# The order of the products inside a weight unit of a two-layer hybrid decoder step

## The chip, the cores and the metric

The kernel runs on 1 core of one Trainium2 chip. The metric is the device time of one execution in microseconds (us), of which three were measured for the kernel before; one more was taken with the profiler.

## The reference, cut to what matters

Two decoder layers work on 264 tokens at once: 256 of a prompt and 8 single samples. Every matrix of a layer is multiplied with all 264 of them.

```
for l in range(DEPTH):                            # DEPTH = 2
    h = rms_norm(x, norm_g[l])
    z = h @ w_in[l]                               # 2048 -> 14*512 + 8 + 4*2048
    y_ret, y_gdn, y_sc, y_pool = four mixers on parts of z     # each 512 wide
    proj = einsum('btnc,ncd->btnd', stack(y), w_branch[l])     # 4 x (512 -> 2048)
    merged = sum_n sigmoid(merge_logits)[n] * proj[n]
    x = x + merged @ w_out[l]                     # 2048 -> 2048
y = rms_norm(x, final_norm_g)
```

Everything is float32. The large products are made out of three faster ones: with w = w_high + w_low and a = a_high + a_low, the kernel computes w_high a_high + w_high a_low + w_low a_high and drops the fourth term.

## The kernel before

**The stream.** All large weights pass through the chip once, as 1216 units of 256 KB (608 in a layer). A unit is 128 partitions x 512 columns, that is four weight tiles of 128x128 (`UK = 4`). It passes four stations, each with a ring of four slots (`RING = 4`):

- SyncE issues the transfer of a unit into `raw` as soon as VectorE has finished the unit that lay in that slot (`reload`, L391 on).
- ScalarE writes the high part: `whi = copy(raw)`, rounded to float32r, L619. It waits for the transfer and for TensorE to have used the unit four places back (`unit_used`). It counts `hi_ready`.
- VectorE writes the low part: `wlo = raw - whi`, L988. It waits for `hi_ready` and counts `lo_ready` (which begins at 4).
- TensorE makes twelve products of 264 columns each, three for each of the four weight tiles, all summed into one PSUM bank of `acc` (L1612 to L1614), and counts `unit_used` with the last one.

So each unit gives TensorE twelve pairs of a weight load (LDWEIGHTS, row name PEld) and a product (MATMUL, row name PE). A wait before a product sits on its weight load.

**The order of the work.** The stages of a layer are written one after the other: G (gated-delta inputs, 64 units), R (retention inputs, 64), S (short convolution, 64), P (pooling, 32), M (merge gates and branch products, 240), X (the last branch, 80), O (output projection, 64). G, X and O are hardware loops on TensorE, the others are written out. Between units ScalarE and VectorE do all the other work of the layer (reading banks out, convolutions, norms, states), in an order fixed by hand: their programs call `split(a, b)` for units a to b-1 between pieces of that work. TensorE's program likewise puts small products (rows `side<-...`) between units. Each engine takes its instructions in program order, so a piece of other work in front of a `split` delays that unit.

**Around the change.** `product` issues the twelve matmuls; `unit`, made by `streamer`, waits and calls it. `blocks`, `merge_units` and stage P call `unit`; at the first unit of a sum they first wait for the bank (`bank_free`), and where the activations are new also for those (`xlo_ready`, `hlo_ready`, `mlo_ready`).

## Time and profile before

| | |
|---|---|
| three runs | 1926.74, 1929.48, 1931.14 us; median 1929.48 |
| the profiled execution, its own time | 1929.79 us |
| its span, first to last instruction | 1927.7 us (2.1 us of the time lie around it) |
| busy: PE, PEld, DVE, ACT, POOL | 1897.2, 1871.8, 1309.9, 1054.4, 147.6 us |
| mean granted TensorE clock | 0.994 |
| transfers | 356.39 MB, 185 GB/s, DMA engines 55 to 75% busy |

Engine names in rows: PE is TensorE's matmul, PEld its weight load, DVE is VectorE, ACT is ScalarE, POOL is GpSimd. The end of a matmul is modelled and consecutive ones overlap, so PE counts as busy during short stalls; how long a product really takes is read from the distance of two starts. A row `a <- b` says that a was released by b. `<- issue` marks idle time for which the profile shows no releaser.

### The profile page before, as it was taken

The numbers are of one execution on the slowest core, as the hardware profiler recorded it, in microseconds if no ns is written. First come the engines' busy times: TensorE is split into PE (matmuls) and PEld (weight loads), VectorE is DVE, ScalarE is ACT, GpSimd is POOL, SyncE is SP. The second block draws the span as 40 slices with busy tenths as digits, with TensorE's granted clock in tenths as the row PEclk, the third lists the DMA queues.
The fourth block names the chain that finished last, engine by engine and source line by source line (L and its number), as shares of the span: only waits on it lengthen the run. The fifth ranks groups of instructions, "written<-read, shape, count | busy, mean of one in ns | idle before, by whom it ended". The sixth has DMA issues, their size and how long they took to land.

```text
span 1927.7 us, 47925 instructions
## 1 busy us (share of the span) xinstructions
PE 1897.2 (98%) x16728; PEld 1871.8 (97%) x16728; DVE 1309.9 (68%) x2478; ACT 1054.4 (55%) x1970; POOL 147.6 (8%) x270
## 2 busy tenths in 40 slices
PE   9999999999999999999999999999999999999996
PEld 8999999999999999999999999999999999999996
DVE  7887677666665665667688776676665665666666
ACT  6556567544555554545555565664455555555554
POOL 1121110001000000000011111110100000000000
PEclk9999999999999999999999999999999999999998
DMA  7655666556666666666566566755566766666554
GB/s 241 188 162 176 215 197 186 185 149 183 197 202 183 189 176 184 176 184 175 183 188 179 171 175 208 223 176 159 173 195 185 205 187 179 178 179 185 179 181 159
DMA packets 186469, 356.39 MB, mean 185 GB/s; under 512 B 21136, under 2 KB 21616, under 8 KB 186320
## 3 DMA queue, kind: packets, MB, share of 16 engines
q1 hardware_dynamic: 178128, 326.04, 56.7%
q0 software_dynamic: 8192, 28.26, 4.6%
q8 instruction: 106, 1.74, 0.4%
q14 instruction: 43, 0.35, 0.1%
HBM read 341.59 MB, written 12.62 MB: 184 GB/s over the span
## 4 chain that ended last, share of the span: by engine, by line
PE 87%; DVE 5%; DMA 3%; ACT 3%; issue 1%; SPq 0%; DVEq 0%; ACTq 0%; POOLq 0%
PE acc L1612 28%; PE acc L1613 27%; PE acc L1614 27%; DMA raw<-w_stream 2%; DVE wlo L988 2%; ACT whi L619 1%; DVE wide L1011 1%; PE side L1673 0%; DVE share L1069 0%; DMA x<-x_in 0%; DVE state L1249 0%; PE side L1851 0%; PE side L1883 0%; DVE share L1331 0%; DMA share<-vrow_out 0%
## 5 line engine op out<-in xcount | busy, mean ns | idle before, releaser
L988 DVE TENSOR_TENSOR wlo<-raw,whi 128x512 fp32r<-128x512 f32 x1219 | 831.8, 695 | 477.1 <-ACT whi L619 467.6
L619 ACT ACTIVATE whi<-raw 128x512 fp32r<-128x512 f32 x1219 | 754.8, 629 | 643.4 <-PE acc L1614 492.9
L1612 PE MATMUL acc<-act_hi,whi 128*128 128x264 f32 x3328 | 961.2, 289 | 5.5 <-DVE wlo L988 4.7
L1614 PE MATMUL acc<-act_hi,wlo 128*128 128x264 f32 x3328 | 944.1, 284 | 0.0
L1613 PE MATMUL acc<-act_lo,whi 128*128 128x264 f32 x3328 | 943.6, 284 | 0.0
L1612 PEld LDWEIGHTS acc<-act_hi,whi 128*128 128x128 f32 x3328 | 627.8, 189 | 13.5 <-DVE wlo L988 7.9
L1613 PEld LDWEIGHTS acc<-act_lo,whi 128*128 128x128 f32 x3328 | 628.6, 189 | 0.8
L1614 PEld LDWEIGHTS acc<-act_hi,wlo 128*128 128x128 f32 x3328 | 625.4, 188 | 0.0
L1612 PE MATMUL acc<-y_hi,whi 128*128 128x264 f32 x1536 | 439.5, 286 | 1.1 <-DVE wlo L988 1.0
L1613 PE MATMUL acc<-y_lo,whi 128*128 128x264 f32 x1536 | 435.9, 284 | 0.0
L1614 PE MATMUL acc<-y_hi,wlo 128*128 128x264 f32 x1536 | 434.9, 283 | 0.0
L1612 PEld LDWEIGHTS acc<-y_hi,whi 128*128 128x128 f32 x1536 | 289.4, 188 | 3.3 <-issue 2.7
L1613 PEld LDWEIGHTS acc<-y_lo,whi 128*128 128x128 f32 x1536 | 289.5, 189 | 0.3
L1614 PEld LDWEIGHTS acc<-y_hi,wlo 128*128 128x128 f32 x1536 | 288.4, 188 | 0.0
L1372 DVE TENSOR_TENSOR share<-share,acc 128x264 f32<-128x264 f32 x96 | 41.1, 428 | 18.0 <-ACT share L847 10.4
L1374 DVE TENSOR_TENSOR wide<-wide,share 128x264 f32<-128x264 f32 (+1 forms) x96 | 41.6, 433 | 6.2 <-DVE share L1372 2.4
L629 ACT ACTIVATE share<-x 128x264 f32 x32 | 13.6, 425 | 50.0 <-DVEq L1595 50.0
L1069 DVE SCALAR_TENSOR_TENSOR share<-share,par 128x288 f32<-128x288 f32 x72 | 37.4, 520 | 2.0 <-DVE share L1063 1.1
L847 ACT ACTIVATE share<-acc 128x264 f32<-128x264 f32 x96 | 36.2, 377 | 0.2
L995 DVE TENSOR_TENSOR osq<-osq,share 128x264 f32<-128x264 f32 x32 | 13.9, 434 | 23.5 <-ACT share L629 23.5
L1180 DVE RECIPROCAL share<-share 128x264 f32<-128x264 f32 x16 | 28.8, 1797 | 0.0
L561 POOL DMA_DIRECT2D drow_out<-drow x8 | 4.2, 527 | 311.1 <-ACT drow L857 311.1
(285 smaller groups left out, 1093.4 us busy)
## 6 DMA issues: line engine op xcount, KB each, us to landing
raw<-w_stream SPq DMA_DIRECT2D x1220, 256.0 KB, 2.8
state<-ret_in POOLq DMA_DIRECT2D x8, 512.0 KB, 5.3
share<-vrow_out POOLq DMA_DIRECT2D x8, 512.0 KB, 6.5
s_ret<-state POOLq DMA_DIRECT2D x8, 512.0 KB, 4.5
state<-gdn_in POOLq DMA_DIRECT2D x8, 512.0 KB, 5.5
share<-drow_out POOLq DMA_DIRECT2D x8, 512.0 KB, 4.9
s_gdn<-state POOLq DMA_DIRECT2D x8, 512.0 KB, 4.8
x<-x_in SPq DMA_DIRECT2D x4, 528.0 KB, 7.0
```

Source lines behind the costliest of these rows:

```text
L619: sc.activation(whi[:, s, :], raw[:, s, :], ACT.Copy).then_inc(hi_ready, 1)
L847: sc.activation(msig[:, p, :], acc[2 * p][:, 0:N], ACT.Sigmoid).then_inc(bank_free[2 * p], 1)
L988: ve.tensor_tensor(wlo[:, s, :], raw[:, s, :], whi[:, s, :].bitcast(F32), ALU.subtract).then_inc(lo_ready, 1)
L995: ve.tensor_tensor(sq_sum[:, :], sq_sum[:, :], squares[:, buf, :], ALU.add).then_inc(sq_added, 1)
L1011: return ve.scalar_tensor_tensor(out=tile_of(wide, k), in0=tile_of(x, k), scalar=col(par, Q_NG + n * KT + k), in1=rstd[:, :], op0=ALU.mult ...
L1069: ve.scalar_tensor_tensor(out=gconv[:, j, :], in0=gext[:, j, k:k + GC], scalar=col(par, Q_GCW + (it * 3 + j) * GW + k), in1=gconv[:, j, :] ...
L1180: ve.reciprocal(rn2[:, j, :], rn2[:, j, :]).then_inc(grn_step, 1)
L1372: ve.tensor_tensor(mprod[:, p, :], msig[:, p, :], acc[2 * p + 1][:, 0:N], ALU.mult).then_inc(bank_free[2 * p + 1], 1)
L1374: ve.tensor_tensor(dst, dst, mprod[:, p, :], ALU.add).then_inc(merged_ready, 1)
L1612: mm(acc[bank][:, 0:N], w_h, hi[:, k0 + k, :], start=first and k == 0, stop=False)
L1613: mm(acc[bank][:, 0:N], w_h, lo[:, k0 + k, :], start=False, stop=False)
L1614: op = mm(acc[bank][:, 0:N], w_l, hi[:, k0 + k, :], start=False, stop=last and k == UK - 1)
```

## The change

TensorE alone is changed. `product` becomes two functions. Within a unit the eight products with the high weights of all four tiles are issued first, behind a wait for `hi_ready`; then come the four products with the low weights, behind the wait for `lo_ready` that used to stand in front of the whole unit. The twelve products, their operands, the bank and the count `unit_used` at the end are the same; the sum in the bank is made in another order.

```diff
-            def product(bank, slot, hi, lo, k0, first, last):
+            def high_products(bank, slot, hi, lo, k0, first):
                 for k in range(UK):
-                    w_h, w_l = whi[:, slot, k * P:(k + 1) * P], wlo[:, slot, k * P:(k + 1) * P]
+                    w_h = whi[:, slot, k * P:(k + 1) * P]
                     mm(acc[bank][:, 0:N], w_h, hi[:, k0 + k, :], start=first and k == 0, stop=False)
                     mm(acc[bank][:, 0:N], w_h, lo[:, k0 + k, :], start=False, stop=False)
-                    op = mm(acc[bank][:, 0:N], w_l, hi[:, k0 + k, :], start=False, stop=last and k == UK - 1)
+
+            def low_products(bank, slot, hi, k0, last):
+                for k in range(UK):
+                    op = mm(acc[bank][:, 0:N], wlo[:, slot, k * P:(k + 1) * P], hi[:, k0 + k, :], start=False,
+                            stop=last and k == UK - 1)
                 op.then_inc(unit_used, 1)
...
                 def unit(j, bank, hi, lo, k0, first, last):
+                    pe.wait_ge(hi_ready, ub + j + 1)
+                    high_products(bank, j % RING, hi, lo, k0, first)
                     pe.wait_ge(lo_ready, ub + j + 1 + RING)
-                    product(bank, j % RING, hi, lo, k0, first, last)
+                    low_products(bank, j % RING, hi, k0, last)
                 return unit
```

TensorE's program, before, at the first unit of stage P (written out; `bank_free0` frees the bank, `plw_loaded` is a small table):

```order
L1612 MATMUL acc<-act_hi,whi 128x264 [waits lo_ready,bank_free0,plw_loaded]
L1613 MATMUL acc<-act_lo,whi 128x264
L1614 MATMUL acc<-act_hi,wlo 128x264
L1612 MATMUL acc<-act_hi,whi 128x264
L1613 MATMUL acc<-act_lo,whi 128x264
L1614 MATMUL acc<-act_hi,wlo 128x264
```

The same place of the changed kernel, to the next unit's start:

```order
L1612 MATMUL acc<-act_hi,whi 128x264 [waits hi_ready,bank_free0,plw_loaded]
L1613 MATMUL acc<-act_lo,whi 128x264
L1612 MATMUL acc<-act_hi,whi 128x264
L1613 MATMUL acc<-act_lo,whi 128x264
L1612 MATMUL acc<-act_hi,whi 128x264
L1613 MATMUL acc<-act_lo,whi 128x264
L1612 MATMUL acc<-act_hi,whi 128x264
L1613 MATMUL acc<-act_lo,whi 128x264
L1618 MATMUL acc<-act_hi,wlo 128x264 [waits lo_ready]
L1618 MATMUL acc<-act_hi,wlo 128x264 x3
L1612 MATMUL acc<-act_hi,whi 128x264 [waits hi_ready]
```

The wait for the low part moved eight products back, and one for the high part stands where it was. In the loop of stage O a register instruction computes the value of each wait (`mlo_ready`: the new activations). Before, there was one in a unit:

```order
L1621 REGISTER_ALU [waits mlo_ready]
L1612 MATMUL acc<-y_hi,whi 128x264 [waits lo_ready]
L1613 MATMUL acc<-y_lo,whi 128x264
L1614 MATMUL acc<-y_hi,wlo 128x264
L1612 MATMUL acc<-y_hi,whi 128x264
```

In the changed kernel there are two, the second in the middle of the unit:

```order
L1626 REGISTER_ALU [waits mlo_ready]
L1612 MATMUL acc<-y_hi,whi 128x264 [waits hi_ready]
L1613 MATMUL acc<-y_lo,whi 128x264
L1612 MATMUL acc<-y_hi,whi 128x264
L1613 MATMUL acc<-y_lo,whi 128x264
L1612 MATMUL acc<-y_hi,whi 128x264
L1613 MATMUL acc<-y_lo,whi 128x264
L1612 MATMUL acc<-y_hi,whi 128x264
L1613 MATMUL acc<-y_lo,whi 128x264
L1628 REGISTER_ALU
L1618 MATMUL acc<-y_hi,wlo 128x264 [waits lo_ready]
L1618 MATMUL acc<-y_hi,wlo 128x264 x3
```

The instructions of the other engines stand as before.

## Rows read from the trace of the kernel before

**Rows 1.** The page: span, busy time of each engine, two groups of products.

```profile
span 1927.7 us, 47925 instructions
...
PE 1897.2 (98%) x16728; PEld 1871.8 (97%) x16728; DVE 1309.9 (68%) x2478; ACT 1054.4 (55%) x1970; POOL 147.6 (8%) x270
...
L1612 PE MATMUL acc<-act_hi,whi 128*128 128x264 f32 x3328 | 961.2, 289 | 5.5 <-DVE wlo L988 4.7
L1614 PE MATMUL acc<-act_hi,wlo 128*128 128x264 f32 x3328 | 944.1, 284 | 0.0
```

**Rows 2.** Who waited for whom: us in total, times, longest us.

```profile
ACT whi L619 <- PE acc L1614: 492.9, 655, 5.8
...
PEld acc L1612 <- DVE wlo L988: 7.9, 22, 1.4
...
PEld acc L1612 <- issue: 4.8, 11, 1.2
```

**Rows 3.** Stretches: length, then busy us of PE, PEld, DVE, ACT, POOL; clock, DMA.

```profile
1314.00:1342.00 28.00, 25.12 (x187) 24.44 (x185) 13.35 (x34) 13.84 (x26) 0.91 (x1) 0.88 0.48 143
1850.00:1900.00 50.00, 50.00 (x417) 50.00 (x415) 34.07 (x61) 26.51 (x51) 0.00 (x0) 1.00 0.58 179
```

**Rows 4.** Timeline of PE across a unit's start: start us, us, instruction.

```profile
401.23 0.28 PE L1614 MATMUL acc<-y_hi,wlo 128*128 128x264 f32 x1
401.35 0.29 PE L1612 MATMUL acc<-act_hi,whi 128*128 128x264 f32 x1
```

**Rows 5.** Timeline of all engines at 329 us.

```profile
327.66 1.13 ACT L619 ACTIVATE whi<-raw 128x512 fp32r<-128x512 f32 x2
328.31 0.69 DVE L988 TENSOR_TENSOR wlo<-raw,whi 128x512 fp32r<-128x512 f32 x1 [2.38 <-ACT whi L619]
...
329.06 0.39 PE L1612 MATMUL acc<-act_hi,whi 128*128 128x264 f32 x1 [1.14 <-DVE wlo L988]
...
329.29 0.29 PE L1613 MATMUL acc<-act_lo,whi 128*128 128x264 f32 x1
```

**Rows 6.** Timeline of ScalarE, 24 to 37 us.

```profile
26.98 0.63 ACT L619 ACTIVATE whi<-raw 128x512 fp32r<-128x512 f32 x1 [1.37 <-DMA raw<-w_stream]
...
32.83 0.63 ACT L619 ACTIVATE whi<-raw 128x512 fp32r<-128x512 f32 x1 [0.89 <-DMA raw<-w_stream]
...
34.77 0.43 ACT L633 ACTIVATE share<-share 128x264 f32<-128x264 f32 x1
```

**Rows 7.** Timeline of VectorE, the same stretch.

```profile
35.29 0.42 DVE L1055 TENSOR_TENSOR share<-acc,share 128x256 f32<-128x256 f32 x1
```

**Rows 8.** Timeline of the weight loads (PEld), opening: idle before, releaser in brackets.

```profile
28.64 0.19 PEld L1612 LDWEIGHTS acc<-act_hi,whi 128*128 128x128 f32 x1 [0.24 <-DVE wlo L988]
...
53.64 0.19 PEld L1612 LDWEIGHTS acc<-act_hi,whi 128*128 128x128 f32 x1 [0.30 <-DVE wlo L988]
```

**Rows 9.** The same for 110 to 114 us.

```profile
110.20 0.19 PEld L1612 LDWEIGHTS acc<-y_hi,whi 128*128 128x128 f32 x1 [1.19 <-issue]
...
113.41 0.19 PEld L1612 LDWEIGHTS acc<-y_hi,whi 128*128 128x128 f32 x1 [0.23 <-issue]
```

**Rows 10.** Timeline of VectorE, 109 to 114 us.

```profile
111.04 1.31 DVE L1043 TENSOR_TENSOR y_lo<-wide,y_hi 128x528 fp32r<-128x528 f32 x2
```

**Rows 11.** Timeline of the weight loads: five later stalls.

```profile
335.72 0.19 PEld L1612 LDWEIGHTS acc<-act_hi,whi 128*128 128x128 f32 x1 [0.32 <-DVE wlo L988]
...
353.87 0.19 PEld L1612 LDWEIGHTS acc<-act_hi,whi 128*128 128x128 f32 x1 [0.22 <-DVE wlo L988]
...
366.33 0.19 PEld L1612 LDWEIGHTS acc<-act_hi,whi 128*128 128x128 f32 x1 [0.33 <-DVE wlo L988]
...
980.56 0.19 PEld L1612 LDWEIGHTS acc<-act_hi,whi 128*128 128x128 f32 x1 [0.31 <-DVE wlo L988]
...
1312.84 0.19 PEld L1612 LDWEIGHTS acc<-act_hi,whi 128*128 128x128 f32 x1 [0.42 <-DVE wlo L988]
```

**Rows 12.** Timeline of ScalarE at 334 us.

```profile
334.33 1.14 ACT L619 ACTIVATE whi<-raw 128x512 fp32r<-128x512 f32 x2
```

## The prediction

> **What bounds the kernel now.** I read the page first, then the waits, then the stretches, then single stalls. On the page TensorE is busy for 98% of the span and every other engine for at most 68% [rows 1]. The list of waits says the same from the other side: ScalarE, which feeds the stream, waits 492.9 us in all for TensorE to give slots back [rows 2]. So the kernel is bound by TensorE's products, and only what TensorE itself loses can be won. How fast it goes when it doesn't wait is read from a stretch deep in a stage: 417 products in 50 us, 0.120 us each, at full clock [rows 3]. A unit of twelve takes 1.45 us; 1216 units make about 1763 us, and the rest of the span is small products, head, tail and stalls. The change touches neither the number nor the length of the products.
>
> What it can touch is the time in which a unit's first weight load waits. These loads waited 7.9 us in 22 cases for VectorE's low part, and 4.8 us in 11 cases with no releaser named [rows 2]; the two I show of the latter, at 110 and 113 us [rows 9], end where VectorE finishes a low part, so I count them in. Together 12.7 us: a small reserve, 0.66% of the time.
>
> **What one stall costs.** Take the unit at 329.06 us [rows 5]. ScalarE writes the high parts of two units from 327.66 us on, 1.13 us for both, so the first is there at about 328.28. VectorE's low part is there at 328.31 + 0.69 = 329.00, and the product starts 0.06 us after that. The next product follows only after 0.23 us instead of 0.12: a stall costs a restart of about 0.11 us beside its idle time. In the changed kernel this unit starts at 328.28 + 0.06 = 328.34, its eight high products take 8 x 0.12 = 0.97 us, and the low part has been there long before they end. The gain is 329.06 - 328.34 = 0.72 us. Two general bounds follow: a late low part alone costs nothing up to 0.97 us; and where the high part is late too, the gain is only what lies between the two parts, VectorE's 0.69 us and a little.
>
> **Part 1, the wait that moves.** I go through the places in order and ask each time what has been won when the place is left. Times of other places shift with TensorE where ScalarE and VectorE wait for it, and stand still where they wait for a transfer.
>
> Opening, to 31 us: several stalls, but ScalarE waits for transfers here (1.37 us before the row at 26.98), so what is won earlier is swallowed at each next transfer. What counts is the last one. Its high part is there at 26.98 + 0.63 = 27.61, so the unit can start at 27.67 instead of 28.64 [rows 6, 8]. Gain 0.97 us.
>
> 31 to 54 us: VectorE works without a pause from 35.29 on, and that start hangs on ScalarE's root at 34.77, behind a unit whose transfer was late at 32.83 [rows 6, 7]. It doesn't come earlier. TensorE, 0.97 us ahead, meets the same low parts: the stall that ended at 53.64 [rows 8] is met behind the eight high products, and exactly the lead it brings is absorbed by them. The lead stays 0.97 us; nothing is added.
>
> 107 to 114 us, start of stage R: idle 1.19 and 0.23 us [rows 9]. At the first, the low products can begin where the whole unit began (110.20), so the unit ends 0.97 us earlier. At the second the unit also needs `y_lo` of its activations, finished at 111.04 + 1.31 = 112.35 [rows 10]; about 0.15 us later, at 112.50, it may start instead of at 113.41. Gain 0.91 us.
>
> Stage P of the first layer: 0.72 us at 329 as above. At 335.72 the high part is there at 334.33 + 0.63 = 334.96 [rows 11, 12], so the unit may start 0.70 us earlier: this is the same lead, not a second one. At 353.87 and 366.33 VectorE is late with windows and sums while the high parts are early, so the whole stall goes, idle time less the 0.05 us of a normal distance, plus the restart: 0.22 - 0.05 + 0.11 = 0.28 and 0.33 + 0.06 = 0.39 [rows 11]. Together 1.39 us.
>
> Second layer: two stalls near 980, the larger with 0.31 us [rows 11]; twice 0.37 at most, I take 0.7. Stage P repeats the first layer: 0.72 + 0.28, and the last, 0.42 + 0.06 = 0.48 [rows 11], so 1.48 us.
>
> Sum: 0.97 + 0.91 + 1.39 + 0.7 + 1.48 = 5.45, say 5.5 us.
>
> **Part 2, the wait that is added.** Each unit now has two waits on weight loads, and in the loops of stages G, X and O a register instruction more. Queued behind the new wait are the four low products and all after them; ScalarE waits for these through `unit_used`, which still comes with the last product. What does a wait cost that is already fulfilled? Across the unit start at 401.35, which has one, the distance is 0.12 us as inside a unit [rows 4], and the loop of stage O, with a wait and a register instruction in each unit, runs at 0.120 us a product [rows 3]. That gives nothing. The upper bound: the group of products that carries the waits is 961.2 - 944.1 = 17.1 us longer than its neighbour without them, on 3328 / 4 = 832 units [rows 1]. If all of that were the wait itself, and not stalls and restarts, it were 0.021 us a unit, 25 us on 1216. I take zero, since the direct rows show it, and keep the upper bound for a rival. The low part is needed 0.97 us later than before, so the new wait is almost always fulfilled on arrival.
>
> **Part 3, the other order.** The two products with one high weight tile stand together before and after; each product has its own weight load before and after. Cost nothing. Slots come free with the last product as before, so ScalarE, VectorE and SyncE see nothing but the shift. The transfers are issued by `lo_ready`, which doesn't wait for TensorE's middle.
>
> Against the profiled execution: 1929.79 - 5.5 = 1924.3 us. That execution lies 0.3 us above the median of the runs, 1929.48; against the median I forecast **1924.0 us**, 0.28% less. About 0.2% (3.9 us) is what a measurement can tell from no change.
>
> **The rivals.**
>
> *The lead is given back.* TensorE comes earlier to places where it waits for something else, and part of the sum is lost there: before the products of gated-delta chunks (1314 to 1342 us it is busy 25.12 of 28 us [rows 3]), or at transfers. For it: in the opening exactly that happens. Against it: most of those chains begin with a product of TensorE, so they come earlier too. If only the stage P stalls count, the gain is 1.39 + 1.48 = 2.9 us: 1926.6 us, no change that can be told. Chance 0.27.
>
> *More is won.* ScalarE and VectorE get slots sooner, and stalls that I counted as swallowed vanish. With all 12.7 us and 33 restarts of 0.11 us it would be 16 us, 1913; a share of that, 9 us, gives 1920.5. Against it: high parts in the opening hang on transfers. Chance 0.07.
>
> *The added wait costs.* The place is the first low product of each unit. Its weight load must run beside the product before it; if the wait holds it up by a few ns even when fulfilled, that is paid 1216 times. With the upper bound, 25 us less 5.5: 1949; with a third of it, 8 us, 1932. It turns the sign above 5.5 / 1216 = 0.0045 us a unit. Against it stand the two rows at 0.12. Chance 0.09, with the clock's share below.
>
> The Trainium skill, "TensorE: Matmul & The Clock Gate", section "LDWEIGHTS (loading the stationary operand)", puts a load of 128 columns at columns / 1.2 GHz, an estimate of 107 ns; the restart in the trace, 0.11 us, looks like one such load left uncovered. By that rule, if the middle wait uncovered the load in every unit, 1216 x 0.107 = 130 us would be added, about 2054 us. The trace speaks against it, since the same wait at a unit's start uncovers nothing when fulfilled; I give it 0.01 of the 0.09.
>
> *The clock.* Between 1314 and 1342 us the granted clock is 0.88: 28 x 0.12 = 3.4 us are lost at the half level, 1.2 GHz, after TensorE had stood idle [rows 3]. A shifted program may catch more or less of that, some 2 us either way. This widens the range and moves no case.
>
> **How the numbers follow.** My forecast, a gain of 4 to 8 us, has 0.57. Faster by over 0.2% holds it and the larger gain: 0.64. Within 0.2%: 0.27. Slower: 0.09. The forecast's case reaches from 1921.5 to 1925.6; the range takes in the lead given back and the clock above, and a larger gain below: 1919 to 1930. Left out are the costly wait and what lies beyond 10 us of gain.
>
> **What would show it right or wrong.** Right: weight loads of L1612 no longer wait for VectorE, the few stalls left are for ScalarE's high part; the new L1618 loads wait less than 1 us in all; units still take 1.45 us in the middle of stages; the first product after 329 us begins about 2.6 us earlier than before. Wrong: if the distance before the first L1618 product is over 0.125 us throughout, the added wait costs; if the start of layer two is as late as before, the lead was given back.

## The result, and the profile after

The change makes the kernel slower: 1936.21 us (median of 7 runs, 1932.83 to 1938.55) against 1927.87 us (7 runs, 1924.80 to 1931.32) of the kernel before beside it. The ratio is 1.0041, with a 95% interval of 1.0027 to 1.0055. The forecast was 1924.0 us, with a range of 1919 to 1930, so the time lies outside it, and on the wrong side of the kernel before. The profiled execution took 1937.99 us.

The page of the changed kernel, to be held against [rows 1] (lines 1612 and 1613 are now the high products, 1618 the low ones):

```profile
span 1935.9 us, 48103 instructions
...
PE 1906.7 (98%) x16728; PEld 1882.6 (97%) x16728; DVE 1309.8 (68%) x2478; ACT 1053.2 (54%) x1970; POOL 146.6 (8%) x270
...
L1612 PE MATMUL acc<-act_hi,whi 128*128 128x264 f32 x3328 | 859.6, 288 | 3.9 <-ACT whi L619 3.5
...
L1618 PE MATMUL acc<-act_hi,wlo 128*128 128x264 f32 x3328 | 539.9, 284 | 0.0
L1618 PEld LDWEIGHTS acc<-act_hi,wlo 128*128 128x128 f32 x3328 | 459.9, 188 | 0.3 <-DVE wlo L988 0.2
```

The span is 8.2 us longer than before, and PE is busy for 9.5 us more, though it makes the same 16728 products. VectorE's busy time is unchanged and ScalarE's 1.2 us less. So most of the loss is no new wait: TensorE works longer on the same products. The waits, to be held against [rows 2]:

```profile
ACT whi L619 <- PE acc L1618: 487.6, 641, 5.5
...
PEld acc L1612 <- issue: 4.5, 14, 0.7
PEld acc L1612 <- ACT whi L619: 4.5, 8, 1.2
...
PEld acc L1618 <- DVE wlo L988: 0.5, 2, 0.2
```

No first product waits for VectorE's low part any more (before 7.9 us in 22 cases); the two rows for L1612 here sum to 9.0 us, where the two of before made 12.7 us. The waits at the new place, L1618, are two with 0.5 us in all. Here the change does what its mechanism promised.

The pace shows where the loss is. Of the changed kernel, first a stretch of 200 us in the second layer's stages M and X, then the stretch of [rows 3] in stage O; below them the long stretch of the kernel before (columns as in [rows 3]):

```profile
1600.00:1800.00 200.00, 200.00 (x1645) 199.93 (x1644) 121.69 (x206) 101.69 (x185) 0.54 (x1) 1.00 0.62 178
1850.00:1900.00 50.00, 50.00 (x413) 50.00 (x413) 34.04 (x61) 27.56 (x53) 0.00 (x0) 1.00 0.60 179
```

```profile
1600.00:1800.00 200.00, 200.00 (x1654) 199.93 (x1654) 122.47 (x206) 102.10 (x187) 0.54 (x1) 1.00 0.62 179
```

At full clock, with PE never idle, 200 us hold 1645 products where they held 1654. That is 121.6 ns for one against 120.9 ns. A count in a short stretch is coarse, since products that overlap its edges count too: the 417 in 50 us of [rows 3] gave 0.120 us and hid the tenths that decide here.

To measure it without edges I take, from the start times of the trace, all units in which no two starts lie more than 145 ns apart and whose predecessor is a stream product too (1045 of 1216 before, 1056 after), and add their twelve distances. I call the mean **the undisturbed unit**: 1451.0 ns before, 1460.7 ns after. All unit times below are worked out in this way. The 9.7 ns on 1216 units make 11.8 us. The distances, in ns, for three consecutive units at 1881 us of each kernel (each number is the distance in front of that product, the last one the sum):

```
before   118 119 120 120 123 122 122 118 120 123 129 120   1454
         121 122 115 120 120 125 119 123 121 122 118 120   1446
         118 119 120 120 123 122 122 118 120 123 129 120   1454
after    121 116 120 125 125 120 129 121 120 120 119 122   1458
         126 121 126 123 123 122 121 121 116 124 123 122   1468
         121 117 119 119 125 122 120 123 123 122 120 122   1453
```

The pattern is regular: before, it repeats after two units, each distance within 1 ns; afterwards it is another one, which repeats after four units (the fourth has 1461 ns). No single product carries the loss. The one behind the new wait (the ninth distance) varies from 115 to 127 ns by the unit; its mean over all undisturbed units is 121.2 ns, no more than that of the others (121.8 ns), and without the new wait (experiment 1) it is 121.2 ns too.

**Stage by stage.** The lengths are the distances between the first products of consecutive stages; "order" is 0.64 us for 64 units, which is what stages R of layer two and O of either layer grew by, without any stall that changed.

| place | after less before, us | less the order | forecast |
|---|---|---|---|
| head and G, layer 1 | -0.40 | -1.04 | -0.97 |
| R, layer 1 | -0.38 | -1.02 | -0.91 |
| P, layer 1 | -1.06 | -1.38 | -1.39 |
| G, layer 2 | +0.09 | -0.55 | -0.7 |
| P, layer 2 | -0.40 | -0.72 | -1.48 |
| S, both layers | +0.89 and +1.91 | +0.25 and +1.27 | 0 |

The gains at the forecast places sum to 4.7 us of 5.5. Then 11.8 - 4.7 = 7.1 us, with the 1.5 us more of stage S and -0.4 us for the rest (M, X and the tail): 8.2 us, the difference of the spans. In stage S the order costs more than 0.64 us: an undisturbed unit grows from 1448.0 to 1461.6 ns there, 0.87 us in 64 units. So layer one has no net loss in waits in S, and layer two 1.0 us. The small retention products of that stage (`side<-share,vt`) do wait longer than before, 3.1 us in three cases where they waited 1.5 us in one; the first line is of the kernel before, the second of the changed one:

```profile
PEld side L1718 <- issue: 1.5, 1, 1.5
```

```profile
PEld side L1725 <- issue: 3.1, 3, 1.3
```

### The profile page after: what moved, and what is told of

It is laid out like the page before. It is cut to its first block, busy times and chain, and to the rows that moved or that the text cites. A ratio compares the mean times of both kernels' runs of the same rounds, so it can differ in the third digit from the quotient of the medians.

```text
span 1935.9 us, 48103 instructions
## 1 busy us (share of the span) xinstructions
PE 1906.7 (98%) x16728; PEld 1882.6 (97%) x16728; DVE 1309.8 (68%) x2478; ACT 1053.2 (54%) x1970; POOL 146.6 (8%) x270
## 4 chain that ended last, share of the span: by engine, by line
PE 79%; DVE 7%; DMA 6%; ACT 4%; issue 2%; SPq 0%; DVEq 0%; ACTq 0%; POOLq 0%
PE acc L1612 25%; PE acc L1613 25%; PE acc L1618 25%; DMA raw<-w_stream 5%; DVE wlo L988 3%; ACT whi L619 2%; DVE state L1249 1%; DMA share<-vrow_out 0%; DVE wide L1011 0%; PE side L1815 0%; ACT L754 0%; DVE share L1261 0%; PE side L1680 0%; DVE share L1069 0%; DMA x<-x_in 0%
## 5 line engine op out<-in xcount | busy, mean ns | idle before, releaser
L1612 PE MATMUL acc<-act_hi,whi 128*128 128x264 f32 x3328 | 859.6, 288 | 3.9 <-ACT whi L619 3.5
L1613 PE MATMUL acc<-act_lo,whi 128*128 128x264 f32 x3328 | 847.1, 285 | 0.0
L1612 PEld LDWEIGHTS acc<-act_hi,whi 128*128 128x128 f32 x3328 | 626.3, 188 | 9.6 <-ACT whi L619 4.5
L1618 PE MATMUL acc<-act_hi,wlo 128*128 128x264 f32 x3328 | 539.9, 284 | 0.0
L1618 PEld LDWEIGHTS acc<-act_hi,wlo 128*128 128x128 f32 x3328 | 459.9, 188 | 0.3 <-DVE wlo L988 0.2
L1612 PE MATMUL acc<-y_hi,whi 128*128 128x264 f32 x1536 | 393.6, 286 | 0.1
L1613 PE MATMUL acc<-y_lo,whi 128*128 128x264 f32 x1536 | 390.9, 285 | 0.0
L1612 PEld LDWEIGHTS acc<-y_hi,whi 128*128 128x128 f32 x1536 | 288.7, 188 | 2.0 <-issue 1.3
L1618 PE MATMUL acc<-y_hi,wlo 128*128 128x264 f32 x1536 | 249.0, 284 | 0.0
L1618 PEld LDWEIGHTS acc<-y_hi,wlo 128*128 128x128 f32 x1536 | 212.5, 188 | 0.2 <-DVE wlo L988 0.2
```

What stands on the lines that cost most here:

```text
L1612: mm(acc[bank][:, 0:N], w_h, hi[:, k0 + k, :], start=first and k == 0, stop=False)
L1613: mm(acc[bank][:, 0:N], w_h, lo[:, k0 + k, :], start=False, stop=False)
L1618: op = mm(acc[bank][:, 0:N], wlo[:, slot, k * P:(k + 1) * P], hi[:, k0 + k, :], start=False, stop=last and k == UK - 1)
```

## The experiments

Each kernel is the kernel before with the edit shown (`high_products` and `low_products` are those of the change; a line `...` stands for lines left out). Intervals are 95%; the median of the kernel before that was measured beside each group is named with it. Runs of a kernel without an interval are single ones, and there the unit's time decides, not the kernel's.

**1 to 4: which part of the change costs?** The kernel before ran at 1929.38 us beside these four.

The new order with one wait, as before in front of the unit:

```diff
+                    pe.wait_ge(lo_ready, ub + j + 1 + RING)
+                    high_products(bank, j % RING, hi, lo, k0, first)
-                    pe.wait_ge(lo_ready, ub + j + 1 + RING)
-                    product(bank, j % RING, hi, lo, k0, first, last)
+                    low_products(bank, j % RING, hi, k0, last)
```

> The changed kernel's order (eight high products, then four low ones), but with the old single wait for the low part at the unit's start and none in the middle. Both theories start from the changed kernel's trace, where an undisturbed unit takes 1460.7 ns against 1451.0 before, 11.8 us over 1216 units. Theory W (the second wait costs): units go back to 1451 ns, the stalls are those of before, the time is that of before within 0.2%. Theory O (the order itself costs): units stay at 1460 ns and the stalls are back too, so the time is 10 to 12 us above before, about 4 us above the changed kernel.

Measured: 1938.73 us, ratio 1.0048 (1.0031 to 1.0065). Undisturbed unit 1460.6 ns, distance by distance as in the changed kernel. Its windows row is that of the changed kernel, and its waits those of the kernel before:

```profile
1600.00:1800.00 200.00, 200.00 (x1645) 199.93 (x1644) 121.62 (x206) 101.66 (x185) 0.54 (x1) 1.00 0.62 178
```

```profile
PEld acc L1612 <- DVE wlo L988: 7.2, 19, 1.1
...
PEld acc L1612 <- issue: 6.4, 15, 1.2
```

The whole loss per unit is there with no added wait at all, and the stalls of before are back. Of theory O the unit's time came, but not the distance to the changed kernel: about 4 us were expected, and the ratios 1.0048 and 1.0041 lie 1.3 us apart, well inside their intervals. The profiled spans are both 1935.9 us. Stage by stage, moving the wait wins 3.9 us at the forecast places against this kernel; 1.6 us of it are lost again in stage S of layer one, where the retention products wait 1.8 us instead of 0.4. Another 2.4 us go in stage M of layer two, where the products of the gated-delta chunks wait 4.1 us instead of 3.1 and the granted clock is at the half level for 6.8 us instead of 3.4. So the moved wait is worth 1.3 us in the end by the medians and nothing by the spans; it can't be told from nothing.

The other half: the old order, but the wait for the low part in front of the first low product, the third of a unit.

```diff
+                    if k == 0:
+                        pe.wait_ge(lo_ready, low_wait)
                     op = mm(acc[bank][:, 0:N], w_l, hi[:, k0 + k, :], start=False, stop=last and k == UK - 1)
...
-                    pe.wait_ge(lo_ready, ub + j + 1 + RING)
-                    product(bank, j % RING, hi, lo, k0, first, last)
+                    pe.wait_ge(hi_ready, ub + j + 1)
+                    product(bank, j % RING, hi, lo, k0, first, last, ub + j + 1 + RING)
```

> The old order (two high products and one low product for each tile), but with two waits in each unit: for the high part at its start and for the low part at its third product. Theory W: units take 1460 ns, 12 us more than before, less up to 2 us since a stalled unit may start two products (0.24 us) earlier; some 10 us slower than before. Theory O: units take 1451 ns, and the time is that of before or up to 2 us less.

Measured: 1934.07 us, ratio 1.002 (1.001 to 1.003). The undisturbed unit takes 1450.9 ns, as before: a second wait that is fulfilled costs nothing that the 1044 undisturbed units would show. The kernel is slower all the same, by 4.7 us of the medians. The waits say what part of this is:

```profile
PEld acc L1616 <- DVE wlo L988: 7.1, 19, 1.1
...
PEld acc L1612 <- issue: 3.7, 14, 0.4
...
PEld acc L1612 <- ACT whi L619: 2.4, 2, 1.4
```

Two products are too short a lead for VectorE's 0.69 us: the stall has only moved to the third product (7.1 us in 19 cases), and some units now stall twice. The stage lengths put 3.2 of the profiled execution's 4.1 us into stage S of layer two. There the retention products wait 2.0 us in three cases and the products of the sample states 1.2 us in one, and in the kernel before neither waits in that stage of that layer. The lines count both layers:

```profile
PEld side L1720 <- issue: 3.2, 4, 1.3
...
PEld side L1729 <- DVE state L1249: 1.2, 1, 1.2
```

What makes their inputs late there was not followed.

The new order in chosen units only: stages P, both layers, the opening with stage G, and the first eight units of stage R (a set `split` given to `streamer`); all others as before.

```diff
+                    if j not in split:
+                        pe.wait_ge(lo_ready, ub + j + 1 + RING)
+                        product(bank, j % RING, hi, lo, k0, first, last)
+                        return
+                    pe.wait_ge(hi_ready, ub + j + 1)
+                    high_products(bank, j % RING, hi, lo, k0, first)
                     pe.wait_ge(lo_ready, ub + j + 1 + RING)
-                    product(bank, j % RING, hi, lo, k0, first, last)
+                    low_products(bank, j % RING, hi, k0, last)
```

> The changed kernel's split only where units stalled before: stage G of the first layer, units 6 to 15 of stage G of the second, the first 8 units of stage R of the first, all of stage P, some 146 units; all others in the old order with one wait. Both theories: the stalls go as in the changed kernel, about 5 us, and 146 units pay 10 ns each, 1.4 us; the time is 3 to 4.5 us below before. If it is not below before, the gain in the stalls is given back elsewhere.

Measured: 1928.80 us, ratio 0.9996 (0.9981 to 1.0011): no difference that can be told. The profiled span, 1926.2 us, is 1.5 us below that of before. The stages gain as forecast, R of layer one 0.96 us, P 1.06 and 1.31 us, and then S and M of layer one are 1.31 and 1.06 us longer. In S the rival that the lead is given back holds: the retention products wait 2.3 us there, before 1.5 us. In M it is not seen: the small products of the gated-delta chunks (`side<-gqkv`) wait 3.4 us as against 3.5 us, but the granted clock is at the half level for 6.8 us there, before for 3.4 us, which alone can be worth 1.7 us. In stage M of layer two it is the other way round (3.4 us, before 6.8), and that stage is 0.43 us shorter.

An order between the two, high and low products by pairs of tiles, one wait:

```diff
+                for half in range(0, UK, 2):
+                    for k in range(half, half + 2):
+                        w_h = whi[:, slot, k * P:(k + 1) * P]
+                        mm(acc[bank][:, 0:N], w_h, hi[:, k0 + k, :], start=first and k == 0, stop=False)
+                        mm(acc[bank][:, 0:N], w_h, lo[:, k0 + k, :], start=False, stop=False)
+                    for k in range(half, half + 2):
+                        w_l = wlo[:, slot, k * P:(k + 1) * P]
+                        op = mm(acc[bank][:, 0:N], w_l, hi[:, k0 + k, :], start=False, stop=last and k == UK - 1)
```

> One wait at the unit's start as before, and an order between the two: high products of tiles 0 and 1, their low products, then the same for tiles 2 and 3. Theory W: 1451 ns a unit, the time of before. Theory O: something other than 1451 ns; if the cost goes with how far the low products are from their tile's high ones, about half, 1455 ns, 5 to 6 us slower than before.

Measured: 1946.04 us, ratio 1.0088 (1.0071 to 1.0105); undisturbed unit 1467.4 ns. The order between is worse than both, where 1455 ns had been expected of a cost that grows with the distance: the cost doesn't grow with how far the low products are moved.

**5 and 6: is it the length of the operand, or which activations come first?** The kernel before ran at 1928.55 us beside 5 to 8.

All stream products with 256 columns instead of 264; the 8 sample columns are left out of them. (Four warm-up products write all of the banks first.)

```diff
-                    mm(acc[bank][:, 0:N], w_h, hi[:, k0 + k, :], start=first and k == 0, stop=False)
+                    mm(acc[bank][:, 0:T], w_h, hi[:, k0 + k, 0:T], start=first and k == 0, stop=False)
```

> The old order and one wait, but each product of the stream runs over the 256 prompt columns only; the 8 sample columns are left out of these sums. At full clock 8 columns less are 3.3 ns. Theory M (the distance of two products is set by the columns plus a fixed part): 120.9 - 3.3 = 117.6 ns, 1411 ns a unit, some 48 us less in all. Theory L (it is set by the weight loads that run beside the products): 120.9 ns and 1451 ns a unit stay, and the time is that of before.

Measured: 1900.31 us (one run); undisturbed unit 1419.6 ns, 118.3 ns a product. Eight columns fewer save 2.6 ns a product, at the same weight loads. So theory L is out: the weight load alone doesn't set the pace, the moving operand has a part in it. Theory M has the direction, but not the size: 31 ns a unit came of 40, and 28 us of 48.

```profile
1600.00:1800.00 200.00, 200.00 (x1694) 199.93 (x1693) 127.50 (x219) 105.24 (x192) 0.54 (x1) 1.00 0.64 184
```

The low activations before the high ones in each pair:

```diff
-                    mm(acc[bank][:, 0:N], w_h, hi[:, k0 + k, :], start=first and k == 0, stop=False)
-                    mm(acc[bank][:, 0:N], w_h, lo[:, k0 + k, :], start=False, stop=False)
+                    mm(acc[bank][:, 0:N], w_h, lo[:, k0 + k, :], start=first and k == 0, stop=False)
+                    mm(acc[bank][:, 0:N], w_h, hi[:, k0 + k, :], start=False, stop=False)
```

> The old order and one wait, but within a tile the product with the low activations comes before the one with the high: w_h a_l, w_h a_h, w_l a_h. The sequence of weight tiles is that of before, the sequence of moving tiles is not. Theory S (the sequence of weight tiles sets the cost): 1451 ns a unit as before. Theory A (it depends on which moving tile is read while which weight tile is loaded): another value than 1451, by some ns either way.

Measured: 1930.71 us (one run), undisturbed unit 1451.0 ns with the pattern of before, distance by distance. The high and the low array lie 16896 bytes apart in a partition, 66 x 256, so exchanging them leaves every start the same modulo 256 bytes. By its number this result is theory S's, the sequence of weight tiles; it fits as well a cost that goes with the starts alone, which the exchange doesn't move. The next five runs test the starts, and 12 and 13 decide against theory S.

**7 to 11: the place of the activation tiles.** A tile is 264 columns of 4 bytes, so consecutive tiles start 1056 bytes apart, 32 modulo 256. Padding moves that, and nothing else of the stream (`raw`, `whi` and `wlo` lie in front of these arrays and stay where they are): to 288 columns (128 modulo 256) for all four activation arrays, or to 320 columns (0 modulo 256) for `act_hi` and `act_lo`.

```diff
-        act_hi = sb("act_hi", [KT, N], F32R)
-        act_lo = sb("act_lo", [KT, N], F32R)
+        act_hi = sb("act_hi", [KT, 288], F32R)[:, :, 0:N]
+        act_lo = sb("act_lo", [KT, 288], F32R)[:, :, 0:N]
...
```

Old order, 288:

> The kernel before, with the tiles of the four activation arrays 288 floats apart instead of 264, so that a tile starts at another offset in its row; the computation is the same. Theory A (addresses): a unit takes another time than 1451 ns, and the pattern of two units (1442, 1458) changes. Theory S (sequence alone): 1451 ns, the same pattern, the time of before within 0.2%.

New order (the changed kernel), 288:

> The changed kernel with the same distance of 288 floats. Theory A: units take another time than 1460.7 ns, and the difference of 9.7 ns to the old order at the same distance changes too, perhaps its sign. Theory S: 1460.7 ns, 8 us above before.

Old order, 320:

> The kernel before, with the tiles of act_hi and act_lo 320 floats (1280 bytes, 5 x 256) apart; y_hi and y_lo stay at 264. Theory T, made from the runs so far: a product costs 120.0 ns when the next moving tile starts at the same place modulo 256 bytes and more when it starts elsewhere (2.5 ns for the 32 bytes from tile to tile of before, 5 ns for the 128 bytes of stride 288). Then the 832 units on act arrays take 1440 ns instead of 1451 and the 384 on y arrays stay at 1451: 9 us less than before, about 1920 us. Rival D (a change of tile costs, wherever it lies): 1450 to 1460 ns on the act arrays too, the time of before or more.

New order, 320:

> The changed kernel with act_hi and act_lo at 320 floats. Theory T: on the act arrays the order no longer matters, 1440 ns as in the old order; on the y arrays 1460 ns; with the 5 us of stalls won, some 10 us below before. Rival D: 1460 ns or more everywhere, 8 us or more above before.

Old order but for the units of the third experiment, 320:

> Stride 320 for act_hi and act_lo, and the split of high and low products only where units stalled before, as in the third run. Theory T: 1440 ns on the act arrays, 1451 on the y arrays except 8 units, and 4 to 5 us of stalls gone: 12 to 14 us below before, about 1916 us, faster than both kernels. Rival D: the time of before or up to 3 us less.

Measured (9 to 11 beside 1928.02 us of the kernel before):

| kernel | us | ratio | interval | unit, ns |
|---|---|---|---|---|
| 7: old order, 288 | 1937.44 | 1.0046 | 1.0029 to 1.0063 | 1459.5 |
| 8: new order, 288 | 1952.70 | 1.0122 | 1.0098 to 1.0146 | 1476.7 |
| 9: old order, 320 | 1924.05 | 0.9981 | 0.9967 to 0.9996 | 1448.5 |
| 10: new order, 320 | 1928.16 | 0.9997 | 0.9981 to 1.0013 | 1449.0 |
| 11: order chosen by unit, 320 | 1921.48 | 0.9963 | 0.9948 to 0.9978 | 1448.0 |

The long stretch of kernel 8, then that of kernel 10:

```profile
1600.00:1800.00 200.00, 200.00 (x1626) 199.87 (x1625) 121.50 (x204) 103.32 (x186) 0.54 (x1) 1.00 0.61 176
```

```profile
1600.00:1800.00 200.00, 200.00 (x1664) 199.93 (x1663) 123.32 (x209) 103.25 (x188) 0.54 (x1) 1.00 0.64 180
```

The same products in the same order pass at 1626 or at 1664 in 200 us, depending only on where their moving operands lie: the address matters, that much is shown. The penalty of the new order is 17.2 ns at 288, 9.7 at 264, and 0.5 at 320. But the last is a mean over two kinds of units. In experiment 10 the stages that read only the padded arrays (G, S and P), all of whose tiles start at the same place modulo 256, take 1447.9 ns a unit, against 1452.4 in experiment 9, so there the new order is the faster one; those that read `y`, unpadded (R and O), keep the penalty, 1459.8 against 1450.2. Experiment 11 is the version that beats both kernels, with the padded arrays and the new order only where the stalls are: 6.5 us below the kernel before. It had been expected at about 1916 us.

The theory of starts missed on all three: it wanted 1920 us of experiment 9 and got 1924.05, some 10 us less than before of experiment 10 and got no difference, and 1440 ns for every unit on padded arrays, where the mean is 1447.1 in experiment 9 and 1443.9 in experiment 10. The distances of experiment 9 show two patterns, in ns for consecutive products (a unit of stage G of layer one, then three units of stage G of layer two):

```
120 120 120 120 120 120 120 120 120 120 120 120   1440
126 124 116 120 121 126 124 116 120 120 126 124   1463
120 126 124 116 120 121 126 124 116 120 121 126   1460
124 116 120 120 126 124 116 120 121 126 124 116   1453
```

A constant 120, or a cycle of five distances that sum to about 607 ns. The two come on the same products with the same addresses: in experiment 10 the last 36 units of stage G, the same products on the same addresses in both layers, take 1440 ns each in layer two, all distances 120, and 1455.8 ns on the average in layer one, in the cycle. There a pattern, once begun, holds from unit to unit for 50 us and more; in the loops of this stage it changed, in both experiments, only where the stream had stalled. So the pace depends, besides the addresses, on how the stream of products was last interrupted.

**12 and 13: weights or activations?** The order changes two sequences at once, that of the weight tiles and that of the moving tiles. These two kernels take one from each kernel (before: 1926.71 us beside them). In the first:

```diff
+                old = [(part, k) for k in range(UK) for part in "hhl"]
...
+                new_moving = [(act, k) for k in range(UK) for act in (hi, lo)] + [(hi, k) for k in range(UK)]
+                for i, ((part, kw), (act, ka)) in enumerate(zip(old, new_moving)):
+                    w = {"h": whi, "l": wlo}[part][:, slot, kw * P:(kw + 1) * P]
+                    op = mm(acc[bank][:, 0:N], w, act[:, k0 + ka, :], start=first and i == 0, stop=last and i == 3 * UK - 1)
```

> This kernel has the weight tiles in the order of the kernel before, but the moving tiles (high and low activations) in the sequence of the changed one, with one wait; so some of a unit's products pair a weight tile with another activation tile than the reference does, and low x high terms are partly replaced. Loads, products, columns and waits are as many as before. Theory M (the sequence of the moving tiles sets the pace): the undisturbed unit takes 1460.7 ns, as in the changed kernel. Theory W (the sequence of the weight tiles sets it): 1451.0 ns, as before. A value between, or outside both, means that the two sequences act together.

In the second, the reverse:

```diff
+                new = [("h", k) for k in range(UK) for _ in range(2)] + [("l", k) for k in range(UK)]
+                old_moving = [(act, k) for k in range(UK) for act in (hi, lo, hi)]
...
+                for i, ((part, kw), (act, ka)) in enumerate(zip(new, old_moving)):
...
```

> The counterpart: the weight tiles in the sequence of the changed kernel (high ones first), the moving tiles in that of the kernel before; the same kind of products are paired differently from the reference. Theory M (the sequence of the moving tiles): the undisturbed unit takes 1451.0 ns. Theory W (the sequence of the weight tiles): 1460.7 ns. Anything else: they act together.

Measured: 1460.6 ns (1937.64 us, one run) and 1451.0 ns (1929.47 us, one run).

```profile
1600.00:1800.00 200.00, 200.00 (x1646) 199.93 (x1645) 121.65 (x206) 101.77 (x186) 0.54 (x1) 1.00 0.63 178
```

```profile
1600.00:1800.00 200.00, 200.00 (x1655) 199.93 (x1654) 122.31 (x206) 101.98 (x187) 0.54 (x1) 1.00 0.63 179
```

These are the counts of the changed kernel and of the kernel before, to one product. Of the two sequences, that of the moving tiles sets the pace and that of the weight tiles does nothing to it; theory M is shown. Experiment 6 adds that exchanging high and low activations, which leaves the starts alike modulo 256, does nothing either.

**14 and 15: is it the number of steps?** If each step of the moving operand's start to another place costs, few steps must be fast and many slow. Before: 1928.98 us beside them. One tile for all twelve, then another tile at each (the edits are shown against experiment 12, with the moving tiles so chosen and the old sequence of weights):

```diff
-                new_moving = [(act, k) for k in range(UK) for act in (hi, lo)] + [(hi, k) for k in range(UK)]
+                new_moving = [(hi, 0)] * (3 * UK)
```

> All twelve products of a unit take the high activations of its first tile as moving operand; low activations and the other three tiles of the unit are left out of the stream's products. Weight tiles, loads, columns and waits as in the kernel before. Theory T (each step of the moving operand's start to another place modulo 256 bytes costs about 2.5 ns when it is 32 bytes and about 5 ns when it is 128 bytes; the pace without steps is 120.0 ns): there is one step in a unit, of four tiles or 128 bytes, at its start: 12 x 120.0 + 5 = 1445 ns. Rival F (the pace doesn't hang on steps, the old sequence is merely a good pattern and any other is worse): 1451 ns or more.

```diff
-                new_moving = [(act, k) for k in range(UK) for act in (hi, lo)] + [(hi, k) for k in range(UK)]
+                new_moving = [(hi, i % UK) for i in range(3 * UK)]
```

> The moving operand of product i of a unit is tile i modulo 4 of the high activations; low activations are left out of the stream's products. Weight tiles, loads, columns and waits as in the kernel before. Theory T: a step at each of the twelve products, nine of 32 bytes forwards and three from the unit's last tile to a first one (96 bytes back, or, to the next unit, 32 forwards): 12 x 120.0 + 12 x 2.5 = 1470 ns. Rival F (steps don't matter, the high and low tiles' alternation does): 1451 ns or less, since it never alternates.

Measured: 1455.9 ns (1933.26 us, one run) and 1450.0 ns (1925.33 us, one run). Theory T falls on both: one step per unit is slower than twelve. Both numbers lie where rival F had them, but F was worded anew for the second run, and its first wording (any other sequence is worse than the old) falls with the second, whose 1450.0 ns are below 1451.0. Experiment 14 also shows, with one tile read over and over inside a unit, units of 1440 ns (277 of 1049, 74 of them twelve times 120) beside units of 1454 to 1470 ns, among them those of 1462 and 1463 ns with the cycle of experiment 9. So even a constant address inside a unit doesn't fix the pace. That fits with experiment 10: some state runs on from product to product. What it is, no run shows.

## Why the prediction was wrong

**The step that failed is Part 3, the other order, "Cost nothing".** It compared numbers of products and loads before and after, and took the distance of two starts for a constant. It is not: it hangs on the sequence of moving tiles and on their addresses, between 120.0 ns (the 315 units of 1440 ns in experiment 9) and 123.3 ns (1480 ns, in 859 of the 1057 undisturbed units of experiment 8) as a mean over a unit. Measured price of the step: 9.7 ns a unit, 11.8 us in all, more than twice the gain. Experiment 1 separates it from the rest of the change, 12 and 13 name the sequence. The sign of a wrong forecast that had been named for the start of layer two was of no use here: layer two starts 2.0 us later than before, which looks as if all lead had been lost, but is the price of 608 units less the gain of layer one.

The rows could not have given this price, since none had another order in it; that is why it had to be bounded from both sides. The prediction bounded the wait (by 0.021 us a unit) and not the order. And little was enough: a hidden loss of 0.0045 us a unit turns the sign, which is 0.4 ns a product, 0.3% of its time, and no row read to 0.01 us can exclude that.

**Part 1, the stalls, held in mechanism and nearly in size at each place, but not in the sum.** 4.7 us of 5.5 came at the places, and in the first layer each within 0.11 us. At the end of the kernel less is left: 1.6 us go again at the retention products of stage S, and against experiment 1, which has the same order, 1.3 us are left by the medians. Experiment 3 agrees: its gain of 0.8 us by the ratio and the 1.4 us that its 146 units pay for the order make 2.2 us, at most 5.1 by its interval. So even with an order that costs nothing the forecast of 5.5 us was too high. The stall at 329 [rows 5] shows how the terms look:

```profile
327.93 1.14 ACT L619 ACTIVATE whi<-raw 128x512 fp32r<-128x512 f32 x2
328.57 0.69 DVE L988 TENSOR_TENSOR wlo<-raw,whi 128x512 fp32r<-128x512 f32 x1 [2.49 <-ACT whi L619]
328.59 0.19 PEld L1612 LDWEIGHTS acc<-act_hi,whi 128*128 128x128 f32 x1 [0.71 <-ACT whi L619]
328.59 0.39 PE L1612 MATMUL acc<-act_hi,whi 128*128 128x264 f32 x1 [0.50 <-ACT whi L619]
...
328.82 0.28 PE L1613 MATMUL acc<-act_lo,whi 128*128 128x264 f32 x1
```

TensorE starts when the high part is there, 0.66 us behind ScalarE's start, and goes on while VectorE still writes `wlo`. It starts 0.47 us earlier than before, and not the 2.6 us that the prediction named: the 199 units until then had paid 2.2 us for the order (0.62, 0.60 and 0.87 us in G, R and S, and the rest in P). What had been mis-sized is stage P of layer two, 0.72 for 1.48 us. Experiment 3 did win it, 1.31 us and 0.32 us of order, so the forecast stall was there. In the changed kernel the first unit's load, at 1280.26 us, still waits 1.23 us, now for ScalarE's high part, and in experiment 3 0.35 us. The difference is ScalarE's, not the transfers': in the changed kernel its chain of small work before that high part (`ab_abs` to `beta`) starts 0.96 us late, waiting for VectorE's `ab_x`, which stands behind two low parts; in experiment 3 it doesn't wait there.

In the opening and at 335 the loads now wait for ScalarE instead (0.87 and 0.31 us idle), as the prediction worked out; one at 22 us has no releaser named, and one of the two waits at L1618 is here too:

```profile
22.52 0.19 PEld L1612 LDWEIGHTS acc<-act_hi,whi 128*128 128x128 f32 x1 [0.73 <-issue]
...
26.72 0.54 PEld L1618 LDWEIGHTS acc<-act_hi,wlo 128*128 128x128 f32 x4 [0.24 <-DVE wlo L988]
28.13 0.19 PEld L1612 LDWEIGHTS acc<-act_hi,whi 128*128 128x128 f32 x1 [0.87 <-ACT whi L619]
...
335.26 0.19 PEld L1612 LDWEIGHTS acc<-act_hi,whi 128*128 128x128 f32 x1 [0.31 <-ACT whi L619]
```

**Part 2, the added wait, held:** zero. Two rows of 0.5 us in all at L1618, and 1450.9 ns a unit in experiment 2. The price of 0.021 us a unit, kept as an upper bound, was stalls and restarts, as assumed: in the undisturbed units of before the first product lasts 283.0 ns in the trace, no longer than the other eleven (281.7 to 285.7). With it falls the rival that ended slower; the sign turned by another mechanism, and the chance of 0.09 for slower was too small because only one mechanism had been allowed to make it slower. The rule from the Trainium skill, "TensorE: Matmul & The Clock Gate", section "LDWEIGHTS (loading the stationary operand)", was taken there for an estimate of 2054 us should the middle wait uncover a load in each unit; the trace has nothing of it, 115 to 127 ns at that place in all undisturbed units.

**The lead given back** was a rival for 1926.6 us. It doesn't turn the sign here, but it is at work beside the order: in the changed kernel at the retention products (3.1 us of waits for 1.5), and in experiment 3, where only some 146 units pay for the order and 3.3 us are won in three stages, yet no measurable gain is left. Had the order cost nothing, this rival and not the forecast would have been the likelier by these runs.

**More won:** no. **The clock:** the first stretch of [rows 3], 1314 to 1342 us, reads 0.92 after against 0.88, but only because its 6.8 us at the half level begin 4.3 us later and reach less of the window; they are as long as before.

**What stays open** is why the sequence of moving tiles matters. Shown are: it is the moving operand's addresses (7 to 10, 12, 13), not the weights', not the wait, not the number of columns alone (5). Not shown is the rule. A cost for each step of the start modulo 256 bytes fitted most of the first eight kernels (4 steps a unit before, 8 after), but not experiment 4, which has 8 steps too and took 1467.4 ns, and it fell with experiments 9, 14 and 15. Addresses are not all of it, as experiment 10 shows. No row tells whether it is memory that is read, or the array, that delays.

## What to carry to other kernels

In a kernel that is bound by one engine over thousands of like instructions, reordering them is not free until it is measured: here two thirds of a per cent of each came to 11.8 us, more than twice what the stalls gave back. Count the instructions in a long window (200 us) rather than read single distances, and bound the price of an order from both sides as one does that of a wait. Split an operation only where the trace shows it stalling, and count what is won at the end of the kernel, not at the stall; and if the operand's padding is free, try another stride, since here it was worth from 2.5 ns less to 8.5 ns more a unit in the old order, and from 11.7 ns less to 16.0 ns more in the new one.

## What the runs showed of the hardware that was not expected

- The distance of two 264-column float32r products, each with its own weight load, was 120.0 to 123.3 ns as a mean over a unit at full clock, by the order of the moving tiles and by their stride in SBUF (1056, 1152 or 1280 bytes); at 1056 bytes the distances in stage O repeated within 1 ns, every two units in the old order and every four in the new one.
- With the same instructions and addresses two patterns exist, a constant 120 ns and a cycle of five (about 124, 116, 120, 121, 126 ns). In the loops of stage G of experiments 9 and 10 one of them held until the stream stalled.
- 8 columns fewer save 2.6 ns a product, and leave 118.3 ns for 256 columns.
- A wait that is fulfilled, on a weight load inside a unit, costs nothing that the 1044 undisturbed units of experiment 2 would show (1450.9 against 1451.0 ns).
